# A transformer layer on eight cores: the depthwise convolution computed by VectorE and GpSimd during attention, and the merge stage normalized one group ahead

## What was changed

The convolution leaves TensorE and the merge. During attention VectorE multiplies and accumulates three of the four channel chunks, 30 operations a batch (18 before the batch's output is evicted, 12 behind it), and GpSimd the fourth with separate products and additions, and then the sums over chunks of the results and of their squares, 23 operations a batch. Convolution results and both sums go to HBM in float32. The merge loads them; TensorE needs one matmul for each sum; the products, the normalized chunk and its bfloat16 form have two buffers; the next group's variance and root are computed between the sixth and seventh gated products of a group, and its normalization among the residual steps. The root is a power on GpSimd over 128x512. Of the weights, the merge's and two of the eleven blocks of the MLP's up weights are loaded during attention, four blocks during the merge, and five with the down weights in stage 4, after the roots of the first window.

```diff
+WUP_P2, WUP_P3, WUP_P4 = (0, 5), (1, 6, 2, 7), (3, 8, 4, 9, 10)
...
+    k.cv_scr = scr("cv_scr", [4, 128, NTOK], F32)
+    k.pq_scr = scr("pq_scr", [2, 128, NTOK], F32)
...
+GW = 572
+CONV_DVE, CONV_POOL = 30, 23
+CONV_CH = ((0, 3), (3, 4))
+CONV_OPS = (93, 61)
...
+def conv_vector(nc, k, n0, n1):
+    V, c, b = nc.vector, k.c, k.p2
+    for n in range(n0, min(n1, N_CONV_DVE)):
+        g, m = n // 93, n % 93
+        j, ch = m // 3, m % 3
+        if m == 0:
+            conv_start(V, k, 0, g)
+        src, dst = conv_views(k, 0, g, ch, j, b.ca[0][g % 2][:, ch, :])
+        w = c.colsB[:, j * 4 + ch:j * 4 + ch + 1]
+        if j == 0:
+            V.tensor_scalar(out=dst, in0=src, scalar1=w, scalar2=None, op0=ALU.mult).then_inc(k.conv_step[0], 1)
+        else:
+            V.wait_ge(k.conv_step[0], 93 * g + m - 2)
+            V.scalar_tensor_tensor(out=dst, in0=src, scalar=w, in1=dst, op0=ALU.mult, op1=ALU.add).then_inc(k.conv_step[0], 1)
+
+
+def conv_gpsimd(nc, k, n0, n1):
+    G, c, b = nc.gpsimd, k.c, k.p2
+
+    def product(g, j, out):
+        src, dst = conv_views(k, 1, g, 0, j, out)
+        G.tensor_scalar(out=dst, in0=src, scalar1=c.colsB[:, j * 4 + 3:j * 4 + 4], scalar2=None, op0=ALU.mult).then_inc(k.conv_step[1], 1)
+
+    for n in range(n0, min(n1, N_CONV_POOL)):
+        g, m = conv_pool_item(n)
+        acc = b.ca[1][g % 2][:, 0, :]
+        if m >= 61:
+            conv_sum(nc, k, g, m - 61)
+            continue
+        if m == 0:
+            conv_start(G, k, 1, g)
+            product(g, 0, acc)
+        elif m == 1:
+            product(g, 1, b.ct[1][:])
+        else:
+            j = m // 2
+            G.wait_ge(k.conv_step[1], 61 * g + (m if m == 60 else m - 1))
+            if m % 2 == 0 and j < 30:
+                product(g, j + 1, b.ct[(j + 1) % 3][:])
+            else:
+                G.tensor_tensor(out=acc, in0=acc, in1=b.ct[j % 3][:], op=ALU.add).then_inc(k.conv_step[1], 1)
+
+
+def conv_sum(nc, k, g, o):
+
+    G, b = nc.gpsimd, k.p2
+    s0, s1, p, q = b.s01[0][:], b.s01[1][:], b.pq[g % 2][:, 0, :], b.pq[g % 2][:, 1, :]
+    a0, a1, a2 = (b.ca[0][g % 2][:, ch, :] for ch in range(3))
+    a3 = b.ca[1][g % 2][:, 0, :]
+    out, i0, i1, op, need = ((p, a0, a1, ALU.add, 0), (s0, a0, a0, ALU.mult, 0), (s1, a1, a1, ALU.mult, 0), (p, p, a2, ALU.add, 1),
+                             (q, s0, s1, ALU.add, 3), (s0, a2, a2, ALU.mult, 5), (p, p, a3, ALU.add, 4), (s1, a3, a3, ALU.mult, 5),
+                             (q, q, s0, ALU.add, 6), (q, q, s1, ALU.add, 9))[o]
+    if o == 0:
+        G.wait_ge(k.conv_step[0], 93 * (g + 1))
+        G.wait_ge(k.conv_step[1], 61 * (g + 1))
+        if g >= 1:
+            G.wait_ge(k.stat_step, 10 * g)
+        if g >= 2:
+            G.wait_ge(k.st_pq[g % 2], 16 * (g // 2))
+    if need:
+        G.wait_ge(k.stat_step, 10 * g + need)
+    G.tensor_tensor(out=out, in0=i0, in1=i1, op=op).then_inc(k.stat_step, 1)
...
     for h in range(4):
         G.memset(b.Va[:, h, :, 128:VW], 1.0).then_inc(k.vones, 1)
         G.dma_start(out=b.Va[:, h, 32:36, 0:128], in_=k.cv[:, h * 128:(h + 1) * 128].rearrange("(t p) d -> p t d", p=128)).then_inc(k.ld_cv, 16)
-    for u, x in enumerate(p2_units()):
-        rs = b.sm[:, u % 4, 12:12 + x[3] // 128]
-        G.wait_ge(k.oms_done, u + 1)
-        G.tensor_tensor(out=rs, in0=rs, in1=c.nhalf[:, 0:x[3] // 128], op=ALU.pow).then_inc(k.orstd_done, 1)
+    units = p2_units()
+    for bi, batch in enumerate(p2_batches()):
+        for u in batch:
+            rs = b.sm[:, u % 4, 12:12 + units[u][3] // 128]
+            G.wait_ge(k.oms_done, u + 1)
+            G.tensor_tensor(out=rs, in0=rs, in1=c.nhalf[:, 0:units[u][3] // 128], op=ALU.pow).then_inc(k.orstd_done, 1)
+        if bi == 1:
+            for i, w, src in zip(WPROJ_SEM, (b.wap, b.wcp, b.wout), (k.w_attn_proj, k.w_conv_proj, k.w_out)):
+                G.dma_start(out=w[:], in_=src.rearrange("(k p) n -> p k n", p=128)).then_inc(k.ld_w[i], 16)
+            for i in WUP_P2:
+                G.dma_start(out=k.wup[i][:], in_=wup_cols(k, i)).then_inc(k.ld_w[i], 16)
+        conv_gpsimd(nc, k, CONV_POOL * bi, CONV_POOL * (bi + 1))
...
+        conv_vector(nc, k, CONV_DVE * bi, CONV_DVE * bi + 18)
         for u in batch:
             V.wait_ge(k.onT_mm, u + 1)
             if u >= 2:
                 V.wait_ge(k.st_on[u % 2], 16 * (u // 2))
             nq = units[u][3]
             V.tensor_copy(out=b.onTg[u % 2][:, 0:nq], in_=b.pX[:].bitcast(BF16)[:, 0:nq]).then_inc(k.on_evac, 1)
+        conv_vector(nc, k, CONV_DVE * bi + 18, CONV_DVE * (bi + 1))
...
 def p3_gpsimd(nc, k):
     G, b = nc.gpsimd, k.p3
-
-    def clear(g):
-        if not p3_full(g):
-            if g >= 2:
-                G.wait_ge(k.conv_mm, 4 * (g - 1))
-            G.memset(b.gluw[g % 2][:], 0.0).then_inc(k.glu_clear, 1)
-
-    G.dma_start(out=b.wap[:], in_=k.w_attn_proj.rearrange("(k p) n -> p k n", p=128)).then_inc(k.ld_w[0], 16)
-    G.dma_start(out=b.wcp[:], in_=k.w_conv_proj.rearrange("(k p) n -> p k n", p=128)).then_inc(k.ld_w[1], 16)
-    G.dma_start(out=b.wout[:], in_=k.w_out.rearrange("(k p) n -> p k n", p=128)).then_inc(k.ld_w[2], 16)
-    clear(0)
+    def root(g):
+        G.wait_ge(k.var_step, 3 * g + 3)
+        G.tensor_tensor(out=b.rstd[:], in0=b.rstd[:], in1=k.c.nhalf[:, 0:1].broadcast_to([128, 512]), op=ALU.pow).then_inc(k.rstd3_done, 1)
+
+    for i in WUP_P3:
+        G.dma_start(out=k.wup[i][:], in_=wup_cols(k, i)).then_inc(k.ld_w[i], 16)
+    root(0)
     for g in range(NG):
-        if g + 1 < NG:
-            clear(g + 1)
         for dc in range(8):
+            if dc == 6 and g + 1 < NG:
+                root(g + 1)
             n = 8 * g + dc
             G.wait_ge(k.t12_done, 2 * n + 2)
             if dc == 0 and g >= 1:
                 G.wait_ge(k.out_mm, 8 * g)
-            G.tensor_tensor(out=b.mergedT[:, dc, :], in0=b.t1[:], in1=b.t2[:], op=ALU.add).then_inc(k.mg_done, 1)
+            G.tensor_tensor(out=b.mergedT[:, dc, :], in0=b.t1[n % 2][:], in1=b.t2[n % 2][:], op=ALU.add).then_inc(k.mg_done, 1)
         for i in range(4):
             tt = 4 * g + i
             G.wait_ge(k.x1_gate, 2 * tt + 2)
-            G.wait_ge(k.ld_x[tt % 2], 16 * (NT // 2 + tt // 2 + 1))
-            G.tensor_tensor(out=b.x1t[tt % 2][:], in0=b.x1t[tt % 2][:], in1=b.xt[tt % 2][:], op=ALU.add).then_inc(k.x1_done, 1)
+            G.wait_ge(k.ld_x3[tt % 3], 16 * (tt // 3 + 1))
+            G.tensor_tensor(out=b.x1t[tt % 2][:], in0=b.x1t[tt % 2][:], in1=b.xt[tt % 3][:], op=ALU.add).then_inc(k.x1_done, 1)
...
+    def stats(g):
+        T.wait_ge(k.ld_pq[g % 2], FM_STORED + 16 * (g // 2 + 1))
+        if g >= 1:
+            T.wait_ge(k.mean_done, g)
+            T.wait_ge(k.var_step, 3 * g - 1)
+        for s in range(2):
+            T.matmul(b.pS[s][:], lhsT=c.onesf[:], rhs=b.pqw[g % 2][:, s, :], start=True, stop=True).then_inc(k.sum_mm, 1)
...
+    def out(g, i, half):
+        tt = 4 * g + i
+        if tt >= 1:
+            T.wait_ge(k.x1_gate, 2 * (tt - 1) + half + 1)
+        for kc in range(8):
+            if i == 0 and half == 0:
+                if kc == 0:
+                    T.wait_ge(k.mg_done, 8 * g + 5)
+                elif kc >= 5:
+                    T.wait_ge(k.mg_done, 8 * g + kc + 1)
+            last = T.matmul(b.pM[half][:], lhsT=b.mergedT[:, kc, i * 128:(i + 1) * 128], rhs=b.wout[:, kc, half * 512:(half + 1) * 512],
+                            start=(kc == 0), stop=(kc == 7))
+        last.then_inc(k.out_mm, 1)
...
+        T.wait_ge(k.ld_on[g % 2], FM_STORED + 16 * (g // 2 + 1))
+        for dc in range(4):
+            proj(g, dc)
+        if g + 1 < NG:
+            stats(g + 1)
+        for dc in range(4, 8):
+            proj(g, dc)
         for i in range(4):
+            out(g, i, 0)
+            out(g, i, 1)
...
+    def variance(g):
         V.wait_ge(k.mean_done, g + 1)
+        V.tensor_tensor(out=b.msq[:], in0=b.mean[:], in1=b.mean[:], op=ALU.mult).then_inc(k.var_step, 1)
         V.wait_ge(k.sum_mm, 2 * g + 2)
+        V.wait_ge(k.var_step, 3 * g + 1)
         if g >= 1:
             V.wait_ge(k.nrm_done, 4 * g)
+        V.scalar_tensor_tensor(out=b.rstd[:], in0=b.pS[1][:], scalar=1.0 / 512, in1=b.msq[:], op0=ALU.mult, op1=ALU.subtract).then_inc(k.var_step, 1)
+        V.wait_ge(k.var_step, 3 * g + 2)
+        V.tensor_scalar(out=b.rstd[:], in0=b.rstd[:], scalar1=EPS, scalar2=None, op0=ALU.add).then_inc(k.var_step, 1)
+
+    def normed(g, cc):
+        n = 4 * g + cc
+        if cc == 0:
+            V.wait_ge(k.ld_cw[g % 2], FM_STORED + 16 * (g // 2 + 1))
+        if n >= 2:
+            V.wait_ge(k.cvT_done, n - 1)
+        V.tensor_tensor(out=b.tmp[cc % 2][:], in0=b.cvw[g % 2][:, cc, :], in1=b.mean[:], op=ALU.subtract).then_inc(k.sub_done, 1)
+        V.wait_ge(k.sub_done, n + 1)
+        if cc == 0:
+            V.wait_ge(k.rstd3_done, g + 1)
```

(247 more changed lines are left out.)

170 lines of the change are left out of this document (67 added, 103 removed).

## What the kernel has to compute

```python
h = rmsnorm(x, w_norm1) * (1 + scale1) + shift1
proj = h @ w_in                                  # q, k, v, u, g
o = diff_attention(q, k, v, lam)                 # two softmaxes a head, 4 heads; latents also read 512 cached keys
o = rmsnorm(o, w_head_norm) * (1 - lam_init)
attn_out = o @ w_attn_proj
glu = u[..., :512] * sigmoid(u[..., 512:])
cv = silu(layernorm(dwconv(glu, w_conv_dw)))     # depthwise, width 31, 512 channels
conv_out = cv @ w_conv_proj
merged = sigmoid(g[..., :1024]) * attn_out + sigmoid(g[..., 1024:]) * conv_out
x = x + gate1 * (merged @ w_out)
h = rmsnorm(x, w_norm2) * (1 + scale2) + shift2
up = dwconv(h @ w_up, w_ffn_dw)                  # width 3
x = x + gate2 * ((silu(up[..., :2816]) * up[..., 2816:]) @ w_down)
y = rmsnorm(x, w_final_norm)
```

## Baseline

| what | value |
|---|---|
| time, median of 3 runs (lowest, highest) | 4519.36 us (4239.03, 4577.16) |
| profiled execution: its own time, span of the slowest core | 4241.44 us, 4239.9 us |
| busy share of the span, PE / DVE / ACT / POOL | 87% / 40% / 51% / 18% |
| stretch 815 to 1930 us (attention): busy PE / DVE / ACT / POOL | 1075.34 / 286.40 / 1070.19 / 46.45 us |
| convolution matmuls, busy | 273.2 us |
| diagonal weights on VectorE at the start of the merge, from 1952.82 us | 27.56 us |
| last output projection of the merge begins, first up projection's eviction on ScalarE begins | 2899.62, 3001.63 us |
| longest wait of ScalarE for an x tile at the start of the MLP | 52.6 us |

### One profiled run, no edit

How to read it: one execution, slowest core, us unless ns; L and a number is a source line. 1 busy time by engine, 2 the same in 40 slices (tenths; PEclk the granted TensorE clock), 3 DMA queues, 4 the chain that set the end, 5 groups by cost and what they waited for, 6 DMA issues and landing times.

```text
span 4239.9 us, 71666 instructions; the slowest of 8 cores (4226.0 to 4239.9 us)
## 1 busy us (share of the span) xinstructions
PE 3686.7 (87%) x24986; PEld 1976.9 (47%) x24986; DVE 1674.8 (40%) x3115; ACT 2171.9 (51%) x3339; POOL 762.2 (18%) x775
## 2 busy tenths in 40 slices
PE   5999999799999999995676777763799999999888
PEld 4444444465566665663222333431344444444565
DVE  3555521022222222224233222231566666566565
ACT  2544454499999999992110011111455555555453
POOL 1000000000000000000122222213233333333333
PEclk9999999899999999997888888886899999999999
DMA  8634333400000000005222233216611111111110
GB/s 179 181 130 140 104 108 112 125 13 12 13 12 14 12 14 12 13 11 123 70 70 70 76 100 104 70 40 123 125 60 50 60 50 59 51 55 39 54 56 31
DMA packets 197285, 291.03 MB, mean 69 GB/s; under 512 B 37314, under 2 KB 145338, under 8 KB 196426
## 3 DMA queue, kind: packets, MB, share of 16 engines
q1 hardware_dynamic: 169082, 254.99, 18.3%
q0 software_dynamic: 27856, 31.46, 5.0%
HBM read 224.52 MB, written 93.34 MB: 75 GB/s over the span
## 4 chain that ended last, share of the span: by engine, by line
PE 76%; DVE 6%; ACT 5%; issue 4%; POOL 4%; DMA 3%; SPq 0%; DVEq 0%; POOLq 0%; ACTq 0%
PE pO L974 15%; PE pa L42 10%; PE pb L42 10%; PE pD L1518 9%; PE pS L953 9%; PE pcv L42 6%; PE pgg L42 3%; PE pSt L42 3%; PE pM L42 2%; PE pq L42 2%; PE pk L42 2%; PE pv L42 2%; POOL mergedT L1165 1%; DMA xh<-x_scr 1%; PE pAB L42 1%
## 5 line engine op out<-in xcount | busy, mean ns | idle before, releaser
L1017 ACT ACTIVATE PT<-pS 128x1024 bf16<-128x1024 f32 (+1 forms) x1184 | 1085.0, 1074 | 46.5 <-PE pS L953 44.0
L974 PE MATMUL pO<-Va,PT 128*128 128x129 bf16 x9216 | 731.6, 222 | 14.8 <-ACT PT L1017 6.9
L974 PEld LDWEIGHTS pO<-Va,PT 128*128 128x128 bf16 x9216 | 525.9, 98 | 281.6 <-issue 273.4
L42 PE MATMUL pa<-h2T,wup 128*128 128x512 bf16 (+2 forms) x2112 | 430.5, 347 | 41.5 <-DVE ta L1634 38.0
L953 PE MATMUL pS<-qTt,kTa 64*128 64x512 bf16 x2304 | 452.6, 383 | 8.6 <-DMA Va<-v_scr 4.5
L42 PE MATMUL pb<-h2T,wup 128*128 128x512 bf16 (+2 forms) x2112 | 430.3, 347 | 0.0
L1518 PE MATMUL pD<-wdn,actT 128*128 128x512 bf16 (+2 forms) x1804 | 395.6, 379 | 0.0
L1463 POOL TENSOR_TENSOR actT<-ta,tb 128x510 bf16<-128x510 f32 (+2 forms) x264 | 288.3, 1092 | 510.0 <-ACT ta L1563 510.0
L1233 ACT ACTIVATE cvo<-pcv 128x512 f32<-128x512 f32 x40 | 23.9, 597 | 673.5 <-PE pcv L42 673.5
L1583 ACT ACTIVATE ta<-pa,colsC 128x510 f32<-128x510 f32 (+2 forms) x264 | 163.0, 618 | 391.8 <-POOL actT L1463 300.2
L42 PEld LDWEIGHTS pa<-h2T,wup 128*128 128x128 bf16 x2112 | 202.8, 98 | 238.6 <-issue 64.6
(11 more groups left out here) (180 smaller groups left out, 4445.0 us busy)
## 6 DMA issues: line engine op xcount, KB each, us to landing
wa<-w_ada SPq DMA_DIRECT2D x12, 2048.0 KB, 10.6
xt<-xs SPq DMA_DIRECT2D x40, 512.0 KB, 5.4
sgT_scr<-sgTg SPq DMA_DIRECT2D x40, 512.0 KB, 3.3
sgw<-sgT_scr SPq DMA_DIRECT2D x10, 2048.0 KB, 10.8
x3t<-xs SPq DMA_DIRECT2D x40, 512.0 KB, 6.2
x_scr<-x1t SPq DMA_DIRECT2D x40, 512.0 KB, 3.3
xh<-x_scr SPq DMA_DIRECT2D x39, 512.0 KB
xr<-x_scr SPq DMA_DIRECT2D x32, 512.0 KB, 4.1
```

The costliest lines, as they stand in the source:

```text
L42: last = T.matmul(out, lhsT=lhsT, rhs=rhs, start=(i == 0), stop=(i == n - 1), **kw)
L974: last = T.matmul(acc_ap(b, acc), lhsT=b.PT[n % PT_RING][:, a * 512 + qc * 128:a * 512 + (qc + 1) * 128], rhs=values[:, kt, 0:129], start= ...
L1017: S.activation(out=b.PT[n % PT_RING][:].rearrange("p (a q) -> p a q", a=2)[:, :, 0:nq], in_=b.pS[n % 2][:, :, 0:nq], func=AF.Exp, scale=0. ...
```

## Timing with the edit

The changed kernel is slower: 5049.16 us median of 4 runs (4832.69 to 5180.45), against 4380.09 us before (4 runs, 4239.03 to 4577.16).

| stage | before, us | after, us | difference |
|---|---|---|---|
| projections, to the first score matmuls | 803 | 798 | -5 |
| attention | 1149 | 1528 | +379 |
| merge | 953 | 1194 | +241 |
| MLP | 1334 | 1301 | -33 |

The account below looks back on a forecast made before the run. It took no engine as full in the merge, whose groups wait in line, and attention as bound by ScalarE's exponentials. 4240 - 310 - 28 - 45 + 35 + 30 gave about 3920 us; predicted 3930, range 3720 to 4330.

Parts of the forecast that it names:

- The shape of the merge: Merge: of a group's 92.2 us, about 36 us stay, plus the power on GpSimd; 61 us a group, 310 saved over ten.
- the 7 us for double buffers: Merge group, projections and output (41.2 us): double buffers save perhaps 7 us.
- the 2 us for the variance: Merge group, projections and output: the inserted variance gives some 2 us back.
- the size of the power: Merge, GpSimd's power over 128x512: taken as 25 us a group, with the addition's 1.26 us as floor and slope giving 75.
- strongest way to the other side: Merge: a power at the measured slope, 50 us more a group, 500 in all, ending near 4420 us, slower.
- attention: Attention, bound by ScalarE at 34.8 us a batch: VectorE's added 20.7 us and GpSimd's 29 us both fit, narrowly.
- late evictions: Attention: operations in order behind waits may delay evictions and cost 30 us.
- the earlier weight loads: Start of the MLP: earlier loads save about 45 of the 52.6 us wait.
- The removed diagonal weights: The diagonal weights, no longer needed, save 28 us.
- the newly exposed first normalization: Merge, first group: its normalization, now exposed once, costs some 35 us.

## Review

### Why the prediction was wrong

The forecast was 3930 us and faster; the kernel took 4832.69 us and became slower by 14%.

**The main cause is the power on GpSimd.** One power over 128x512 took 81.9 us, ten of them 819.6 us. It stands in GpSimd's queue ahead of the last two merged chunks of each group, so the output projection waits for it: TensorE stood 744.6 us waiting for merged chunks, and 84.4 us more for the first group's normalized chunk. With the root computed on ScalarE again, and nothing else undone, the kernel took 4035.69 us against 4240 before the change and 4832.69 with it. So this one operation is worth 797 us and decides the sign.

**The shape of the merge was right.** The prediction said that about 36 us of the 92.2 us of a group would stay, plus the power. One group took 119.5 us, which is 81.9 and 37.6; with the root on ScalarE one took 36.65. Convolution and normalization did leave the group. That the 7 us for double buffers and the 2 us for the variance were right one by one was not measured.

**The step that failed first is the size of the power.** The prediction read 0.57 us for one element a partition and 1.01 us for four from the trace before, worked out about 75 us for 512, and then took 25 as an estimate between that and the cost of an addition. Nothing measured spoke for 25. The slope came near: 81.9 us is 0.160 us an element, at 0.145 forecast. In part that was luck, for the trace before has a third size, two elements in 1.02 us, as long as four, so the small sizes do not lie on one line. At 75 us the sum would have been 4420 us, as the prediction said of its strongest way to the other side. The term was short by 56.9 us a group, 569 us in all.

**The second step that failed is attention.** The prediction let 30 operations of VectorE at 0.69 us and 23 of GpSimd at up to 1.26 us fit into 34.8 us a batch (35.3 by the score matmuls of the whole stage, 1129.5 us over 32), and allowed 30 us for late evictions. Attention lost 379 us, 349 more than that: TensorE's waits for VectorE's evictions rose from 29 to 336 us, and its busy time by 68 us at a lower granted clock (0.86 in place of 0.99). VectorE's operations took 1.24 us, so 30 of them fill 37 us, more than the batch, before its own 9 us of work. The price of 0.69 came from a stage in which GpSimd had been idle for nearly all of the time (busy for 48.5 of 1149 us), and the two engines slow each other: with GpSimd's products and additions cut to 8 of 512 columns the same VectorE operations took 0.82 us, and the kernel 4521.26 us, 311 us less. With VectorE's share cut instead, GpSimd's product fell from 1.96 to 1.62 us and its addition from 1.46 to 1.30, and the score matmuls of attention spanned 1140.7 us, against 1129.5 before the change. GpSimd's load alone would have fitted; its product's price was wrong also, since even so it is 1.62 us and not up to 1.26.

**The two steps together are the miss.** The sum of the prediction was 3920 us, the kernel took 913 us more, and the two steps, 569 and 349 us, account for that; the other terms nearly cancel. Had the power taken the 25 us, the kernel would, as an estimate from these numbers, have taken about 4264 us, which is the time before the change: the faster kernel that was forecast needed both steps to hold. With the root on ScalarE and GpSimd's products and additions on 8 columns at once, the kernel took 3728.15 us, 1104.5 less, where the two alone gave 797.0 and 311.4; so the two costs add.

The Trainium skill says, in SBUF — State Buffer, section Who interferes with whom, that a VectorE instruction with two SBUF inputs contends with a GpSimd instruction that reads SBUF, and that one with at most one, outside the modes that use both of its ports, does not. This case's traces agree in two rows: the multiply-and-add with both tensors in SBUF rose to 1.24 us, while the gated products, with one input in PSUM, took 0.69 us beside GpSimd's additions. A third row does not show it: the subtraction of the mean, with both inputs in SBUF, took 0.67 to 0.69 us all 40 times, nine of them while the power ran on GpSimd.

**The small terms held.** The MLP became 33 us shorter for about 45 forecast from the earlier weight loads; from the last output projection to the first up projection it took 59 us, 95 before, but no run varied the loads alone. The removed diagonal weights and the newly exposed first normalization are inside the 402 us that the merge took with the root on ScalarE (953 before). The kernel of 3728.15 us leaves out most of a quarter of the convolution, so it shows the size of the two costs and is no version of the kernel.

**What stays open.** No run varied where the operands of VectorE's convolution lie, so that the interference comes through SBUF operands rests on which rows slowed, and no run isolated it. Nor did a run move the 18 operations that stand ahead of each batch's eviction in VectorE's queue, so what their place costs, apart from their length, is not known.

### What to carry to other kernels

Where the trace gives only small sizes of an operation, the large one is uncertain by more than their slope says: here one, two and four elements do not lie on a line. A slope is still a measured ground, and splitting the difference with a cheaper operation has none; when the sign of the forecast hangs on it, time that one operation first. A duration holds for the company that the operation had: before work is moved onto two engines at once, look whether the rows that price it ever ran beside each other. And in an in-order queue, one long operation costs what stands behind it, however early its own result is needed.

### What was not expected of the hardware

VectorE's float32 product of the normalization took 2.65 us where it met GpSimd's residual addition, and 0.69 us before the change; in the changed kernel too it took 0.69 us in the first group, with GpSimd idle, and 2.65 in the median of its 40 times (instructions in order of time, the changed kernel):

```profile
2536.58 2.60 POOL L1375 TENSOR_TENSOR x1t<-x1t,xrow 128x1024 f32<-128x1024 f32 x1 [5.15 <-DVE x1t L1489]
...
2537.07 2.65 DVE L1472 TENSOR_TENSOR tmp<-tmp,rstd 128x512 f32<-128x512 f32 x1
```

It started 0.49 us behind the addition and ended 0.54 us behind it, as if it had stood until GpSimd was done. That GpSimd is busy is not enough for this, since the subtraction before it kept its 0.68 us while the power ran. The convolution is milder: 12 of VectorE's multiply-and-adds ran in 13.84 us, 1.15 us each, while GpSimd went on with its products and additions throughout, so there neither engine shut the other out for good.

The cost of the power is not proportional at small sizes: 0.57 us for one element a partition, 1.04 for two and for four in the changed kernel, 81.9 for 512.
